# Three weight blocks of the last output product split by VectorE inside the second attention's loop

### What does this kernel compute?

```python
def diff_attend(q, k, v, lam):
    s = jnp.einsum('bqhcd,bkhcd->bhcqk', q, k).astype(jnp.float32) * (q.shape[-1] ** -0.5)
    p = jax.nn.softmax(s, axis=-1)
    w = p[:, :, 0] - lam * p[:, :, 1]
    return jnp.einsum('bhqk,bkhe->bqhe', w.astype(v.dtype), v)
...
    ox = jnp.moveaxis(ob, 0, 1).reshape(B, L, DIFF_HEADS, 2 * HEAD_DIM)
    ox = (rmsnorm(ox, subln_g) * (1.0 - lam_init)).reshape(B, L, D_MODEL) @ w_out
```

### What does the change do?

ScalarE no longer makes the high parts of blocks 0 to 2 of the output product. VectorE makes both parts, one behind the other: block 0 behind unit 1, block 1 behind unit 4, block 2 behind unit 7 (the second, fifth and eighth). ScalarE still makes the high part of block 3, and VectorE its low part, where they were.

```diff
@@ ScalarE, second attention
                 exps1(u + 2)
             if u == 10:
                 sqrt(0, 8)
-            if u >= 13:
-                hi_upto(B_DOUT + u - 12)
+        at[0] = B_DOUT + SPL
         output1(U1 - 1)
         sqrt(8, 8)
@@ VectorE, second attention
+        def both_parts(b):
+
+            dve.wait_ge(landed[slot_w[b]], land_w[b])
+            dve.wait_ge(used, b - SPL + 1)
+            dve.tensor_copy(WHI[:, b % SPL, :], WRAW[:, slot_w[b], :]).then_inc(hi_done, 1)
+            lo_upto(b + 1)
+
+        DOUT_UNITS = (1, 4, 7)
         maxima1(0)
         maxima1(1)
         combine1(0)
@@
                 maxima1(u + 2)
             if u < U1 - 1:
                 combine1(u + 1)
-            if u >= 13:
-                lo_upto(B_DOUT + u - 12)
+            if u in DOUT_UNITS:
+                both_parts(B_DOUT + DOUT_UNITS.index(u))
             if u == 11:
                 dve.wait_ge(o_raw, 8)
                 sub_norm(0)
         dve.wait_ge(o_raw, U1)
         sub_norm(1)
-        lo_upto(B_DOUT + SPL)
         for b in range(4):
```

### What did one profiled run look like?

How to read it: one execution, slowest core, us unless ns; L and a number is a source line. 1 busy time by engine, 2 the same in 40 slices (tenths; PEclk the granted TensorE clock), 3 DMA queues, 4 the chain that set the end, 5 groups by cost and what they waited for, 6 DMA issues and landing times. The chain is left out here.

```text
span 1778.0 us, 31437 instructions
## 1 busy us (share of the span) xinstructions
PE 1648.5 (93%) x13969; PEld 974.3 (55%) x13969; DVE 537.6 (30%) x843; ACT 382.2 (21%) x665; POOL 35.5 (2%) x71
## 2 busy tenths in 40 slices
PE   5999889999999969986699999999999999999984
PEld 2846678877788858855534544334353443435321
DVE  3427377655333473285500010110101001010102
ACT  3237242222132342175200010100000001010101
POOL 1000100010000000000000000000000000000000
PEclk8999999999999989997699999999999999999998
DMA  9452706576424233006489999999999999999994
GB/s 368 152 190 96 245 29 217 195 275 223 157 95 131 75 110 105 0 1 235 184 321 350 377 363 380 377 408 408 414 405 411 403 408 411 406 410 404 410 402 184
DMA packets 141150, 477.21 MB, mean 268 GB/s; under 512 B 11168, under 2 KB 35096, under 8 KB 122576
## 3 DMA queue, kind: packets, MB, share of 16 engines
q1 hardware_dynamic: 137344, 467.64, 69.2%
q0 software_dynamic: 3664, 7.48, 1.3%
HBM read 473.96 MB, written 1.13 MB: 267 GB/s over the span
## 5 line engine op out<-in xcount | busy, mean ns | idle before, releaser
L1052 PE MATMUL ps<-w_hi,h_t 128*128 128x512 f32 (+1 forms) x960 | 296.5, 390 | 14.5 <-DVE h_t L1696 5.9
L1052 PE MATMUL ps<-w_moe,h_te 128*32 128x512 f32 (+1 forms) x2848 | 256.2, 512 | 6.8 <-DMA w_moe<-in_expert_in_w_dram 4.8
L1052 PE MATMUL ps<-h_t,w_hi 128*128 128x512 f32 (+1 forms) x768 | 222.2, 374 | 11.3 <-DVE h_t L1696 6.8
L1052 PEld LDWEIGHTS ps<-w_hi,h_t 128*128 128x128 f32 x960 | 182.3, 192 | 52.7 <-DVE w_lo L1818 4.3
L1640 DVE TENSOR_TENSOR w_lo<-w_raw,w_hi 128x2048 fp32r<-128x2048 f32 x57 | 130.5, 2292 | 247.2 <-ACT w_hi L679 247.0
L1052 PE MATMUL ps<-w_raw,h_te 128*32 128x256 f32 (+2 forms) x2976 | 192.3, 414 | 6.0 <-DMA w_raw<-in_expert_in_w_dram 6.0
L1052 PE MATMUL ps<-w_lo,h_t 128*128 128x512 f32 (+1 forms) x480 | 186.5, 389 | 0.0
L1052 PEld LDWEIGHTS ps<-w_moe,h_te 128*32 128x32 f32 x2848 | 90.3, 110 | 161.9 <-issue 126.3
L679 ACT ACTIVATE w_hi<-w_raw 128x2048 fp32r<-128x2048 f32 x57 | 109.2, 1918 | 323.5 <-PE ps L1052 323.0
L1052 PEld LDWEIGHTS ps<-h_t,w_hi 128*128 128x128 f32 x768 | 140.6, 190 | 40.0 <-issue 9.7
L1052 PE MATMUL ps<-w_raw,work 128*32 128x512 f32 (+1 forms) x1632 | 148.0, 510 | 1.3 <-DMA w_raw<-in_expert_out_w_dram 1.3
(11 more groups left out here) (260 smaller groups left out, 1230.2 us busy)
## 6 DMA issues: line engine op xcount, KB each, us to landing
w_moe<-in_expert_in_w_dram SPq DMA_DIRECT2D x110, 1024.0 KB, 18.2
w_raw<-in_expert_out_w_dram SPq DMA_DIRECT2D x62, 1024.0 KB, 18.2
w_raw<-in_expert_in_w_dram SPq DMA_DIRECT2D x50, 1024.0 KB, 18.0
w_raw<-in_ada_w_dram SPq DMA_DIRECT2D x48, 1024.0 KB, 5.1
w_moe<-in_expert_out_w_dram SPq DMA_DIRECT2D x34, 1024.0 KB, 13.7
work<-in_expert_in_w_dram SPq DMA_DIRECT2D x32, 1024.0 KB, 17.7
w_raw<-in_expert_in_w_dram SPq DMA_DIRECT2D x64, 512.0 KB, 11.1
w_raw<-in_ffn_in_w_dram SPq DMA_DIRECT2D x44, 512.0 KB, 5.0
```

The lines of the kernel that those rows point to most:

```text
L1052: return pe.matmul(out_, l, r, start=first, stop=last, skip_group_check=True)
```

### How fast was the old version?

| what | value |
|---|---|
| time before, median of 3 | 1780.27 us |
| the profiled execution, its time | 1780.21 us |
| its span in the trace | 1778.0 us |
| TensorE, VectorE, ScalarE busy, share of the span | 93%, 30%, 21% |
| mean granted TensorE clock | 0.968 |
| first scores of the second attention ready, first maximum | 761.80 us |
| starts of the high parts of blocks 0 to 2 on ScalarE (1.92, 1.95, 1.91 us each) | 809.02, 811.89, 817.97 us |
| starts of the low parts of blocks 0 to 2 on VectorE (2.29, 2.28, 2.29 us each) | 810.98, 814.36, 819.90 us |
| first matmul of the output product | 830.24 us |
| first matmul of the first expert | 889.45 us |

### Did it help?

The kernel now needs 0.51% more time.

The change makes the kernel slower: 1788.8 us against 1780.37 us, medians of 6 executions each; the ratio is 1.0051, with a 95% interval of 1.0039 to 1.0063, so 7 to 11 us. The profiled execution took 1784.95 us, with a span of 1782.9 us against 1778.0 before.

What follows compares the result with a forecast made beforehand. It took the second attention's loop to have no room on any engine (VectorE 33.23, ScalarE 33.12, TensorE 34.28 of 37 us). Its terms, 11.2 - 1.2 + 2.0 - 6.2 = +5.8 us, gave 1786.0 us, in 1781.0 to 1790.5.

Steps and rivals of the forecast that it cites:

- VectorE's work: Second attention's loop: a copy and a subtraction per block, 3.7 us a block with the wait, 11.2 for three.
- 1.2 us of gaps: Second attention's loop: small gaps on VectorE take back about 1.2 us of the added work.
- the way to a faster kernel: VectorE's 3.8 us slack absorbs the copies, TensorE's clock holds, tail gives back 8 us: 1779.5 us; faster by over 0.2%: 0.07.
- The slow matmuls behind a stop: Second attention's loop: each stop starves TensorE for 3 to 4 us, then some 0.7 us of slow matmuls, 2 in all.
- What the last units give back: Splits gone behind units 13 to 15: some 4.0 us between two transposes, 2.2 from slow TensorE instructions; 6.2 together.
- The rest of the chain: Product, router and experts hang on the attention's end in one chain, so the shift is carried to the end.

### Why the prediction came out near, and where it was off

The forecast was +5.8 us (1786.0 us); measured were 1788.8 against 1780.37 us, +8.4, and +6.7 in the stages of the trace. The direction was right, and so was the mechanism of the lengthening. That the number came out near is partly luck: the term for slow matmuls was 4.2 us too small, and what comes back at the end was 3.1 us too small (1.6 in the last units and 1.5 in a term that was missing), so that the errors nearly cancelled.

**The main cause.** Splitting three weight blocks inside the attention's loop stops VectorE three times for 3.5 us, in a loop that 10.4 us of added VectorE work made 9.8 us longer. Each stop also starves TensorE for 3.3 to 3.4 us, after which it is granted half its clock (0.50 for the 5 us behind the second and the third stop, 0.62 for 4.1 us behind the first). The trace puts the lengthening of the attention, up to its first normalisation, at 16.0 us: 9.8 for VectorE's own work and 6.2 for the clock, told apart by a kernel with extra matmuls in the stops, whose result nothing reads. Taking the splits out of the last units gives back 7.8 us there and 1.5 in the output product. The balance is +6.7 us in the traces.

**VectorE's work: right.** Forecast were 3.7 us a block less 1.2 us of gaps, 10.0 in all. The copy took 1.22 and the subtraction 2.29 us, and with TensorE's clock held up by extra matmuls the attention was 9.84 us longer than before. The two parts were each some 0.7 us smaller than forecast: three stops of 3.46 us are 10.4, and the loop took back 0.5 of them, half of which lies ahead of the first stop and is not a gap that was filled. So the loop's 3.8 us of missing busy time on VectorE was next to no slack, and the way to a faster kernel, in which that slack swallows the copies, is excluded.

**The slow matmuls behind a stop: the step that failed in size.** The forecast took 0.7 us a stop, 2 in all. It was 6.2 us: with four extra matmuls in each stop, whose result nothing reads, the same VectorE instructions made the attention 6.2 us shorter (49.69 in place of 55.87 us), the clock stayed at 1.00 in and behind the stops, and the maximum behind the second stop waited 0.21 in place of 2.44 us. The rows to count it from were there before the change was made: after the idle stretch in the last units, transposes took 1.11 in place of 0.66 and value products 1.91 in place of 1.06 us. A unit has a pair of scores as well, 2.08 in place of 1.13 us where they were slow in the kernel before. Those three sum to 2.25 us, and all three stand between VectorE and its next maximum. The forecast counted only a part of one unit. The same VectorE instructions in one stop ahead of the loop, where TensorE starts slow in any case, cost 5.3 us less than in three, +10.7 in place of +16.0 us.

The Trainium skill, TensorE: Matmul & The Clock Gate, Part 1, says the array has two rates and falls to the lower one when it has been idle. The trace agrees with the 0.50 and 1.00 of its windows. The page also says that the gate's activity window runs free of the kernel, so that the moment of a change varies. At the first stop the two traces of the change do not show such a variation: VectorE waited 1.60 us behind it in one execution and 1.55 in the other, where it waited 2.43 to 2.44 behind the others. Why the first stop cost less stays open.

**What the last units give back: mis-sized to the other side.** Forecast were 6.2 us, 4.0 of them between the last two units and 2.2 behind them; the change gave back 7.8 from the first normalisation to the second root. Of these, 4.5 lie between the last two units (6.9 us apart before, 2.4 now), 2.3 behind them, and 1.0 ahead of them, which the forecast did not have. With the splits left out altogether, or done ahead of the loop, it was 5.7. The difference of 2.1 us is not the splits: in those two runs, as in the kernel before, TensorE ran at the slow clock behind the pause for the first normalisation (scores of 2.08 us), and in the change it did not (1.13 us). No run shows why, so as far as is known this part of the outcome was chance.

**A term that was missing.** The output product became 1.5 us shorter, since its first matmuls no longer ran slow (0.50 in place of 0.80 us for the first); it did so in every kernel whose last units had no splits.

**The rest of the chain: right.** From the logits to the end the spans agree within 0.3 us (902.9 and 902.6), so the shift is carried through the experts as forecast.

What stays open is the spread. Executions of the change lie between 1784.93 and 1794.53 us, those of the kernel before between 1774.66 and 1782.12. With four extra matmuls in the stops they lie between 1780.5 and 1783.95. In the first six executions of the change the mean granted clock goes from 0.968 at 1784.95 us to 0.963 at 1794.53, which fits longer stretches at the slow clock; but both profiled executions took 1785 us, so where those stretches lie is not shown.

### What carries over to other kernels?

Before moving work to an engine inside a tightly coupled loop, count what the stop does to TensorE: its idle time, and then each of its instructions up to the next thing that the stopped engine needs, at the slow rate; here that second part was more than half of the first (6.2 beside 9.8 us). Work that must stop the loop is better done in one place where TensorE is slow anyway than in several, or with a few matmuls of no use in each stop, no longer than the stop itself: here five left 1.07 us of waiting at each, four 0.21. Both remedies only softened the loss: with the one stop or the extra matmuls the kernel was still 3.2 to 5.5 us slower than before. And an engine that is busy for 90% of a loop made of dependent small instructions can have next to no slack, as VectorE had here.

### What was not expected of the hardware?

VectorE's copy from float32 to fp32r ran at 1.22 us for 128x2048, faster than the scaling form (1.29 us) and than ScalarE's own copy (1.92 us). And idle stretches of TensorE of only 3.35 and 3.32 us were followed by 5 us at a granted clock of 0.50; the first of the three, of 3.36 us, was followed by 0.62 over 4.1 us.
